# The modulation vectors as TensorE's weight, with eight of twelve pieces made between the tiles of the first norm

**Profiler page.** One profiled execution on the slowest core, in us unless ns is written; L12 is line 12 of the kernel. 1 busy time (PEld: TensorE's weight loads), 2 busy tenths in 40 slices (PEclk: granted clock), 3 DMA queues, 4 the chain that ended last, 5 costly groups with the idle time before them and its releaser, 6 DMA issues.

```text
span 2759.4 us, 33942 instructions; the slowest of 8 cores (2700.1 to 2759.4 us)
## 1 busy us (share of the span) xinstructions
PE 2006.5 (73%) x11101; PEld 1095.6 (40%) x11101; DVE 1352.1 (49%) x2362; ACT 1204.4 (44%) x2007; POOL 848.2 (31%) x678
## 2 busy tenths in 40 slices
PE   7977988886584895988878675594688898993000
PEld 7975433333343545433333343442344344441000
DVE  0014355537758674255545757687422222223777
ACT  0016365657866337155666867341122222222333
POOL 0000121114333140111204333132455555553443
PEclk9999999888796898999979887697799999997555
DMA  4454165742214357155681212453446564545887
GB/s 160 152 145 157 31 126 116 149 49 43 43 27 66 136 170 224 29 114 102 134 108 27 43 31 43 119 175 127 151 140 213 178 229 149 200 144 178 283 288 262
DMA packets 94012, 362.96 MB, mean 132 GB/s; under 512 B 30347, under 2 KB 30987, under 8 KB 79760
## 3 DMA queue, kind: packets, MB, share of 16 engines
q0 software_dynamic: 50720, 179.51, 28.0%
q1 hardware_dynamic: 43120, 181.28, 19.5%
HBM read 559.73 MB, written 133.69 MB: 251 GB/s over the span
## 4 chain that ended last, share of the span: by engine, by line
PE 55%; DVE 13%; ACT 13%; issue 9%; DMA 7%; another core or an unknown queue 1%; SPq 1%; DVEq 0%; POOL 0%; ACTq 0%; POOLq 0%
PE ps L1751 8%; PE ps L675 8%; PE ps L402 6%; PE ps L1758 6%; DMA yab<-ypair 4%; PE ps L1395 4%; PE ps L953 3%; PE ps L716 3%; PE ps L943 3%; PE ps L697 2%; PE ps L1420 2%; PE ps L649 2%; DVE ost L1895 2%; DVE P L814 2%; DVE lf L1177 1%
## 5 line engine op out<-in xcount | busy, mean ns | idle before, releaser
L1751 PE MATMUL ps<-W,hTb 128*128 128x512 bf16 x1264 | 307.3, 384 | 18.8 <-DVE hTb L1812 17.4
L675 PE MATMUL ps<-hT,wqk 128*128 128x512 bf16 x1024 | 242.4, 392 | 10.2 <-ACT hcT L466 6.7
L814 DVE SCALAR_TENSOR_TENSOR P<-ps,bias 128x256 f32<-128x256 f32 (+4 forms) x384 | 199.5, 570 | 83.4 <-PE ps L697 69.8
L1711 POOL DMA_INDIRECT W<-wbf,wid_u x158 | 159.1, 1007 | 216.3 <-PE ps L1751 144.3
L757 ACT ACTIVATE Pt<-P 128x768 bf16<-128x768 f32 (+2 forms) x192 | 163.7, 873 | 115.0 <-DVE P L814 113.4
L1801 ACT ACTIVATE yst<-ps 128x512 f32<-128x512 f32 x158 | 94.4, 597 | 261.6 <-PE ps L1758 184.1
L943 PE MATMUL ps<-hT,wq 128*128 128x512 bf16 x768 | 193.7, 412 | 14.3 <-ACT sig L1056 8.0
L1751 PEld LDWEIGHTS ps<-W,hTb 128*128 128x128 bf16 x1264 | 119.9, 99 | 158.7 <-issue 37.4
L1758 PE MATMUL ps<-W,uTb 128*128 128x512 bf16 x632 | 165.6, 385 | 14.4 <-DVE uTb L1820 7.7
L402 PE MATMUL ps<-scT,wst 128*128 128x3 f32 x768 | 164.0, 353 | 16.2 <-DMA wst<-w_mod 16.2
L402 PEld LDWEIGHTS ps<-scT,wst 128*128 128x128 f32 x768 | 163.9, 333 | 16.2 <-issue 16.2
(11 more groups left out here) (273 smaller groups left out, 4025.2 us busy)
## 6 DMA issues: line engine op xcount, KB each, us to landing
wbf<-w POOLq DMA_DIRECT2D x48, 1024.0 KB, 9.0
yab<-ypair SPq DMA_DIRECT2D x32, 1024.0 KB, 7.4
wst<-w_mod SPq DMA_DIRECT2D x12, 2048.0 KB, 8.2
bias<-biasg SPq DMA_DIRECT2D x16, 1408.0 KB, 12.9
xst<-x SPq DMA_DIRECT2D x32, 512.0 KB, 4.5
xres<-x SPq DMA_DIRECT2D x32, 512.0 KB, 5.5
x<-xres SPq DMA_DIRECT2D x32, 512.0 KB, 3.0
xt<-x SPq DMA_DIRECT2D x32, 512.0 KB, 8.3
```

Of the source, the lines that this page charges most:

```text
L675: i = pe.e.matmul(bank(6 + x), wqk[w][:, k, x * 128:(x + 1) * 128], hT[:, k, tsl], start=k == 0, stop=k == 7)
L814: i = e.scalar_tensor_tensor(dst, src, 0.125, bi, ALU.mult, ALU.add)
L1711: pool.e.indirect_dma_start(out=dst[n % NSTR][:], out_offset=None, in_=src, in_offset=bass.IndirectOffsetOnAxis(ap=wid_u[:, n:n + 1], axis ...
L1751: i = pe.e.matmul(bank(b_ + n % 2), hTb[n % 2][:, k, :], W13[n % NSTR][:, base_ + k * 512:base_ + (k + 1) * 512], start=k == 0, stop=k == 7)
```

**Starting point.**

- time, three runs: median 2776.52 us (2744.64 to 2803.89)
- profiled execution, its own time: 2760.89 us
- its span on the slowest core (core 3): 2759.4 us
- spans of all cores: 2700.1 to 2759.4 us
- PE busy / DVE / ACT / POOL: 73% / 49% / 44% / 31%
- mean granted TensorE clock, core 3: 0.869
- modulation matmuls (L402), 768 of them: 164.0 us busy

**Task.**

```python
mod = jax.nn.silu(c) @ w_mod[l] + b_mod[l]                 # c: (B, 1024), w_mod: 1024 x 6144
sh_a, sc_a, ga_a, sh_f, sc_f, ga_f = jnp.split(mod[:, None, :], 6, axis=-1)
mod_c = jax.nn.silu(c_ctx) @ w_mod[l] + b_mod[l]
csh_a, csc_a, cga_a, csh_f, csc_f, cga_f = jnp.split(mod_c, 6)
h = _rms(x, norm_mix[l]) * (1.0 + sc_a) + sh_a             # x: (B, 2048, 1024)
hc = _rms(xc, norm_mix[l]) * (1.0 + csc_a) + csh_a         # xc: (B, 256, 1024)
...                                                        # attention and recurrence on h and hc
x = x + ga_a * (jnp.concatenate([na_out, hg_out], axis=-1) @ w_out[l])
h = _rms(x, norm_ffn[l]) * (1.0 + sc_f) + sh_f
x = x + ga_f * _hier_moe(h, ...)
```

**Modification.** Each piece is now eight matmuls with the three vectors (128 x 3) as the weight and 512 columns of the matrix moving (`mod_pe`). The result is a row of 3 x 512; VectorE copies it to SBUF (`mod_row`), four small matmuls against the identity turn it (`mod_turn`), and one VectorE operation adds the bias into modT (`mod_add`). Pieces 0 to 3 are made ahead of the norm; pieces 4 to 11 are made within its loop for batch element 0, one behind every odd tile. Four piece buffers take pieces 0 to 3, and two of them serve the rest; they lie over buffers that the attention fills later, whose loads wait for the piece that was read there. The barrier between modulation and norm is gone: only the scale-and-shift operations wait for A_a. The vectors are loaded first, before the small constants. In the norm of both batch elements three PSUM pairs rotate where four did, because banks 6 and 7 now hold the modulation.

```diff
-        wst = [A.take("wst%d" % i, [128, 8, 512], F32) for i in range(2)]
...
+        wst = [A.take("wst0", [128, 8, 512], F32)]
...
+        wst.append(Arena(nc, "wst2", A.at).take("wst2", [128, 8, 512], F32))
         ropeC = A.take("ropeC_s", [128, SEQ], F32)
         ropeS = A.take("ropeS_s", [128, SEQ], F32)
+        wst.insert(1, Arena(nc, "wst1", A.at).take("wst1", [128, 8, 512], F32))
...
+        A1 = Arena(nc, "p1b", A.at)
+        junk1 = A1.take("junk1", [128, D], BF16)
+        Dm1 = [A1.take("Dm1_%d" % i, [128, 128], F32) for i in range(3)]
+        modrow = [A1.take("modrow%d" % i, [3, 512], F32) for i in range(2)]
...
+        wst.append(Arena(nc, "wst3", A.at).take("wst3", [128, 8, 512], F32))
...
+        def mod_load(sp, j):
+            w = j if j < 4 else j % 2
+            if j >= 4:
+                sp.wait_ge(*when(PE, "mod", j - 4 if j < 6 else j - 2))
+            sp.e.dma_start(out=wst[w][:].rearrange("p k n -> p (k n)"), in_=wmod_d[j]).then_inc(*done(WMOD[w], j))
+
         def p0_sp(sp):
+            sp.e.dma_start(out=scT[:], in_=cT_d).then_inc(*done(SCT, "all"))
+            for j in range(2):
+                mod_load(sp, j)
...
-            for j in range(12):
-                if j >= 2:
-                    sp.wait_ge(*when(PE, "mod", j - 2))
-                sp.e.dma_start(out=wst[j % 2][:].rearrange("p k n -> p (k n)"), in_=wmod_d[j]).then_inc(*done(WMOD[j % 2], j))
+            for j in range(2, 4):
+                mod_load(sp, j)
...
         def p0_act(act):
-            act.wait_ge(*when(CONST, "all"))
+            act.wait_ge(*when(SCT, "all"))
+            act.e.activation(scT[:], scT[:], AF.Silu).then_inc(*done(ACT, "scT"))
...
+        def mod_pe(pe, j):
+
+            w = j if j < 4 else j % 2
+            pe.wait_ge(*when(WMOD[w], j))
+            claim(pe, [6 + j % 2], (DVE, ("modrow", j)))
+            for k in range(8):
+                i = pe.e.matmul(bank(6 + j % 2)[0:3, :], scT[:, k, :], wst[w][:, k, :], start=k == 0, stop=k == 7)
+            i.then_inc(*done(PE, "mod", j))
+
+        def mod_turn(pe, j):
+            pe.wait_ge(*when(DVE, "modrow", j))
+            claim(pe, [6 + j % 2], (DVE, ("modT", j)))
+            for cc in range(4):
+                i = pe.e.matmul(bank(6 + j % 2)[:, cc * 3:(cc + 1) * 3], modrow[j % 2][:, cc * 128:(cc + 1) * 128], ident32[0:3, 0:3], start=True, stop=True)
+            i.then_inc(*done(PE, "modt", j))
+
+        def mod_row(dve, j):
+            dve.wait_ge(*when(PE, "mod", j))
+            if j >= 2:
+                dve.wait_ge(*when(PE, "modt", j - 2))
+            dve.e.tensor_copy(modrow[j % 2][:], bank(6 + j % 2)[0:3, :]).then_inc(*done(DVE, "modrow", j))
+
+        def mod_add(dve, j):
+            dve.wait_ge(*when(PE, "modt", j))
+            bm = bmodT[:, 4 * j:4 * j + 4].rearrange("p (c o) -> p c o", o=1).to_broadcast([128, 4, 3])
+            dve.e.tensor_tensor(modT[:, 4 * j:4 * j + 4, :], bank(6 + j % 2)[:, 0:12].rearrange("p (c n) -> p c n", n=3), bm, ALU.add).then_inc(*done(DVE, "modT", j))
 
         def p0_pe(pe):
             pe.wait_ge(*when(ACT, "scT"))
-            for j in range(12):
-                pe.wait_ge(*when(WMOD[j % 2], j))
-                claim(pe, [j % 8], (DVE, ("modT", j)))
-                pb = bank(j % 8)
-                for cc in range(4):
-                    for k in range(8):
-                        i = pe.e.matmul(pb[:, cc * 8:cc * 8 + 3], wst[j % 2][:, k, cc * 128:(cc + 1) * 128], scT[:, k, :], start=k == 0, stop=k == 7)
-                i.then_inc(*done(PE, "mod", j))
-            V.here(PE, "end", "p0")
+            for j in range(4):
+                mod_pe(pe, j)
+                if j == 1:
+                    pe.wait_ge(*when(CONST, "all"))
+                if j:
+                    mod_turn(pe, j - 1)
+            mod_turn(pe, 3)
 
         def p0_dve(dve):
...
+            for j in range(4):
+                mod_row(dve, j)
+                if j:
+                    mod_add(dve, j - 1)
+            mod_add(dve, 3)
+            dve.wait_ge(*when(DVE, "modT", 3))
             for n in range(3):
-                dve.e.scalar_tensor_tensor(A_a[:, :, n], modT[:, 8:16, n], 1.0, nmixT[:], ALU.add, ALU.mult).then_inc(*done(DVE))
-                dve.e.scalar_tensor_tensor(A_f[:, :, n], modT[:, 32:40, n], 1.0, nffnT[:], ALU.add, ALU.mult).then_inc(*done(DVE))
-            V.here(DVE, "end", "p0")
...
         def p1_sp(sp, b):
-            enter(sp, before(b))
+            if b:
+                enter(sp, ("p4", b - 1))
             for i in range(N1):
+                if b == 0 and (i < 2 or i >= 6 and i % 2 == 0 and i <= 16):
+                    mod_load(sp, 4 + i if i < 2 else 3 + i // 2)
...
                     act.wait_ge(*when(PE, "p1", b, t))
+                    act.wait_ge(*when(DVE, "A_a"))
...
+                if b == 0 and i >= 3 and i % 2 == 1 and i <= 17:
+                    mod_row(dve, 4 + (i - 3) // 2)
+                if b == 0 and i >= 4 and i % 2 == 0 and i <= 18:
+                    mod_add(dve, 4 + (i - 4) // 2)
+            if b == 0:
+                dve.wait_ge(*when(DVE, "modT", 11))
...
-                claim(pe, [2 * (t % 4), 2 * (t % 4) + 1], (DVE if t % 2 == 0 else ACT, ("p1h", b, t)))
+                claim(pe, [2 * (t % 3), 2 * (t % 3) + 1], (DVE if t % 2 == 0 else ACT, ("p1h", b, t)))
                 for k in range(8):
-                    i = pe.e.matmul(PS[t % 4][:, k * 128:(k + 1) * 128], xst[t % 4][:, k * 128:(k + 1) * 128], Dm1[t % 3][:], start=True, stop=True)
+                    i = pe.e.matmul(PS[t % 3][:, k * 128:(k + 1) * 128], xst[t % 4][:, k * 128:(k + 1) * 128], Dm1[t % 3][:], start=True, stop=True)
                 i.then_inc(*done(PE, "p1", b, t))
+                if b == 0 and t % 2 == 1 and t <= 15:
+                    mod_pe(pe, 4 + t // 2)
+                if b == 0 and t % 2 == 0 and 2 <= t <= 16:
+                    mod_turn(pe, 3 + t // 2)
...
         def na_sp(sp, b):
+            if b == 0:
+                sp.wait_ge(*when(PE, "mod", 2))
...
         def na_pool(pool, b):
-            enter(pool, before(b))
+            if b:
+                enter(pool, ("p4", b - 1))
+            else:
+                pool.wait_ge(*when(PE, "mod", 3))
```

More of the change, by code:

```diff
@@ L175, in program @@
         CONST, ID16 = sem("const_loaded", 16), sem("ident16_loaded", 16)
-        WMOD = [sem("wmod_loaded%d" % i, 16) for i in range(2)]
+        SCT, WMOD = sem("c_loaded", 16), [sem("wmod_loaded%d" % i, 16) for i in range(4)]
         XST = [sem("x_loaded%d" % i, 16) for i in range(4)]
@@ L224, in program @@
         base = G.at
-        A = Arena(nc, "p0", base)
-        wst = [A.take("wst%d" % i, [128, 8, 512], F32) for i in range(2)]
[L228 to L232, removed]
         A = Arena(nc, "p1", base)
         xst = [A.take("xst%d" % i, [128, D], F32) for i in range(4)]
-        junk1 = A.take("junk1", [128, D], BF16)
-        Dm1 = [A.take("Dm1_%d" % i, [128, 128], F32) for i in range(3)]
+        wst = [A.take("wst0", [128, 8, 512], F32)]
         A = Arena(nc, "mix", base)
@@ L244, in program @@
         t2 = [A.take("t2_%d" % i, [128, 512], F32) for i in range(2)]
+        wst.append(Arena(nc, "wst2", A.at).take("wst2", [128, 8, 512], F32))
         ropeC = A.take("ropeC_s", [128, SEQ], F32)
         ropeS = A.take("ropeS_s", [128, SEQ], F32)
+        wst.insert(1, Arena(nc, "wst1", A.at).take("wst1", [128, 8, 512], F32))
         qrot = [A.take("qrot%d" % i, [128, SEQ], BF16) for i in range(2)]
         krot = [A.take("krot%d" % i, [128, SEQ], BF16) for i in range(2)]
-        qraw = [A.take("qraw%d" % i, [128, SEQ], BF16) for i in range(2)]
+        A1 = Arena(nc, "p1b", A.at)
+        junk1 = A1.take("junk1", [128, D], BF16)
+        Dm1 = [A1.take("Dm1_%d" % i, [128, 128], F32) for i in range(3)]
+        modrow = [A1.take("modrow%d" % i, [3, 512], F32) for i in range(2)]
+        bmodT = A1.take("bmodT", [128, 48], F32)
+        qraw = [A.take("qraw%d" % i, [128, SEQ], BF16) for i in range(2)]
+        nmixT = A1.take("nmixT", [128, 8], F32)
+        nffnT = A1.take("nffnT", [128, 8], F32)
+        lbraw = A1.take("lbraw", [128, 16], F32)
+        scT = A1.take("scT", [128, 8, 3], F32)
+        assert A1.at <= A.at + 2 * 2 * LC + 128, (A1.at, A.at)
         kctx = [A.take("kctx%d" % i, [128, LC], BF16) for i in range(2)]
+        wst.append(Arena(nc, "wst3", A.at).take("wst3", [128, 8, 512], F32))
         Vo = A.take("Vo", [128, NT, 4, 192], BF16)
@@ L365, in claim @@
                 held[b_] = freed_by
+        def mod_load(sp, j):
[3 more added lines that the diff above has]
+            sp.e.dma_start(out=wst[w][:].rearrange("p k n -> p (k n)"), in_=wmod_d[j]).then_inc(*done(WMOD[w], j))
         def p0_sp(sp):
+            sp.e.dma_start(out=scT[:], in_=cT_d).then_inc(*done(SCT, "all"))
+            for j in range(2):
+                mod_load(sp, j)
```

(45 more changed lines are left out.)

**After the run.** Faster: a run takes 3.4% less time than it did.

The changed kernel takes 0.966 of the time of the kernel before (95% interval 0.958 to 0.974). 3.4% of the profiled 2760.9 us of before is 94 us. The other two took 2667.4 and 2668.1 us.

The account below looks back on a forecast made before the run. The prediction took DMA to bound the stretch before the attention, 39 MB at 226 GB/s in 172 us (by parts 150 to 175); attention at about 168 us gave 2776.5 - 82 = 2695 us, range 2660 to 2735 us.

Parts of the forecast that it names:

- The step that a matmul record costs 213 ns, the load of a 128 x 128 float32 weight: In the modulation block, each of 768 matmuls costs 213 ns, the load of a 128x128 float32 weight.
- The step that a piece with 512 moving columns takes 6.8 us: In the changed modulation, 0.85 us per matmul with 512 moving columns makes 6.8 us a piece, 82 us for twelve.
- The step that DMA bounds the stretch, 39 MB at 226 GB/s in 172 us: Before the attention, loading bounds modulation and first norm: 39 MB at the norm's 226 GB/s takes 172 us.
- The step that attention starts at about 168 us, 82 us earlier: After modulation and first norm, attention begins at about 168 us where it began at 250.5, 82 us earlier.
- The bounds of 11 to 14 us for a piece and two tiles: In the norm's loop, each of nine pairs of tiles takes 11 to 14 us, as a piece and two tiles are 3 MB.
- The step that everything behind it is unchanged, so that the gain stays: From the attention on, nothing changes or waits for what moved, so nearly all of the 82 us stays.
- The way to the other side: load, matmul and tiles one after the other, 2805 us: In the norm's loop, two buffers serialize 14, 6.8 and 7.8 us eight times: 279 us, 28 us later, 2805 us in all.

**Why the prediction was right, and where its steps were not.**

**The main cause.** The attention, the stage behind the norm, starts 96 us earlier (158.3 us and not 254.5, mean of the eight cores), and more than half of that comes from TensorE's clock in the modulation. Before, its 384 matmuls moved three columns each and ran at the low one of the two levels, 1.2 GHz, for 164 us, without any idle time. With 512 columns moving (the vectors as the weight) they run at 2.4 GHz but for the first microseconds. That part of the change alone brought the attention's start from 254.5 to 191.3 us. That it is the clock, and not the smaller number of weight loads, one run shows: with the matrix still the weight, all 128 x 128 weight loads kept, and only the moving vectors repeated to 126 columns, a weight load fell from 333 to 192 ns, the block from 164.0 to 91.2 us, and attention started at 187.6 us. The clock's own record agrees: in a stretch of that kernel at a granted clock of 0.50 a matmul record took 213 ns, as each of the 768 before, and behind a rise of the clock 111 ns. And with all of the change but the swap of the operands, the last piece of matmuls with three columns ran without a gap at a granted clock of 0.50 (from 200 us on). The rest of the change is worth 33 us on top of the swap, from 191.3 to 158.3; alone it brought 42.7 us (211.8), and the swap on top of that 53.5. So the share of the swap, and with it of the clock, is 53 to 63 us of 96, by the order in which the parts are added. What in the rest brings its 33 to 43 us (eight pieces between the norm's tiles, the dropped barrier, two more piece buffers, the earlier first loads) was not taken apart.

**The step that a matmul record costs 213 ns, the load of a 128 x 128 float32 weight.** It was wrong. The prediction found the same 213 ns as the duration of the norm's weight loads in the stretch of the norm and took the two for one cost. But that row gave a duration, and weight loads overlap; at the high level the records come every 111 to 124 ns. The block's 213 ns is the spacing at the low level. The sign was in the trace: the same weight load had a median of 333 ns in the modulation and 192 in the norm. The granted clock read 1.00 over the whole block only because the trace's record of the clock begins later, with a rise at 194.7 us. The Trainium skill (TensorE: Matmul & The Clock Gate, section "Wait — 56ns, not 53.3ns?") gives a start-to-start time of 106.7 ns for 128 moving columns at the low level and 55.6 ns at the high one. Twice these are 213.4 and 111.2 ns; if each float32 record stands for two such passes, the trace with 126 moving columns agrees (213 ns at a granted clock of 0.50, 7.14 us / 64 = 111.6 ns at the high level). With three moving columns the 213.5 ns (164.0 us / 768) are hardly the moving of the columns; they are the same as with 126, and that the 128 columns of each weight set them is likely, but not shown. The same page of the Trainium skill (section "What's actually happening") ties the level to how busy TensorE has been; here an engine that the profile shows busy without a gap stayed at the low level for 164 us, and the measurement decides.

**The step that a piece with 512 moving columns takes 6.8 us.** Right in size by luck: 7.0 us were measured, in two records of 0.44 us for each matmul at the high level. The estimate scaled a spacing of the low level, once for each matmul, and the two mistakes cancelled. The low level makes a spacing twice as long, and a matmul has two of them. The turn of each piece, 1.0 us and twelve in all, was not priced; it is 12.5 us of TensorE's time.

**The step that DMA bounds the stretch, 39 MB at 226 GB/s in 172 us.** Wrong. TensorE bounds it: from 52 to 153 us it had no idle time after the first wait, and a piece, its turn and two tiles take 6.96 + 0.98 + 3.96 = 11.9 us. The 226 GB/s, at a DMA share of 0.79, was not what the queues can give: the changed kernel reached 318 GB/s while the first pieces came in. The loads are next, though: with half of the matmuls of the pieces in the loop left out (28 us of work) attention came only 18.5 us earlier, and the DMA share was 1.00 at 312 GB/s.

**The step that attention starts at about 168 us, 82 us earlier.** It started at 158.3 us, 96 us earlier in the mean of the cores, and 94.4 us earlier between the slowest cores of the two traces (250.5 and 156.1). So the gain was mis-sized by 12 to 14 us. The bounds of 11 to 14 us for a piece and two tiles held 11.9 at their low end, but by TensorE's sum and not by the loads'.

**The step that everything behind it is unchanged, so that the gain stays.** Right in the mean: from the attention's start to the end the eight cores took 2471 us before and 2469 us after, the slowest ones 2508.9 and 2509.7. Single dies moved by 40 to 50 us either way. A kernel in which only the order and the PSUM banks of the modulation's matmuls were changed, and whose attention started as before, took 52 us more in all, so that the end result agrees this well is in part luck.

**The way to the other side: load, matmul and tiles one after the other, 2805 us.** It did not happen. Even with two buffers, the barrier kept and the vectors as the weight, a piece came every 8.4 us: the next load ran under the matmuls.

**The time.** 2695 us was forecast, 2730 us is the median of all four runs, and the two that the ratio counts took 2667 and 2668 us. The ratio of 0.966 makes about 94 us less, 12 more than forecast. The forecast was near because the rate assumed for the loads led to 168 us where TensorE's real sum led to 158, not because the bounding engine was named rightly.

**What to carry to other kernels.**

Where an engine is busy without a gap, compare the duration of one and the same instruction form (a weight load of one size) between stretches before taking its spacing for a cost: 333 against 192 ns gave the low clock away where the granted clock read 1.00. A granted clock of 1.00 ahead of the first event in the trace's record of the clock says nothing. A block of float32 matmuls with very few moving columns may gain as much from moving more of them, even useless ones, as from swapping the operands: 91 us with 126 columns, 99 us with the operands swapped and the results turned, 164 us with three columns. And a rate of loading read in one stretch is a floor for what the queues give, not a ceiling: 226 GB/s at a DMA share of 0.79 in the norm, 318 GB/s at 0.99 in the changed kernel. Even a share near 1 does not name one rate: the kernel before moved 184 GB/s at 1.03 from 190 to 200 us, where the first tiles of x and the attention's weights are loaded.

**What the runs showed of the hardware that was not expected.**

- TensorE stayed at the low level for 164 us of matmuls without idle time, 128 x 128 weights and three columns moving; the same with 126 columns rose to the high level 5.0 us after its first matmul, so that its first piece took 9.78 us and later ones 7.39 us.
- The profile's granted clock reads 1.00 up to the first event in its record of the clock, also where durations show the low level: up to 194.7 us in the kernel before, up to 22.6 us with 126 columns.
- Matmuls with three columns also slow what stands beside them: between the norm's tiles they took 142.2 us and not 164.0, while the norm's own rose from 38.0 to 57.1 us. The granted clock was 0.60 in that mix, so the one kind gained and the other paid.
- Small matmuls behind wide ones kept the high level: the turn, 3 x 128 weights and three columns, took 0.98 us for eight records, 123 ns each, with weight loads of 187 ns.
- One core's loads reached 312 to 318 GB/s over 40 to 85 us with all eight cores loading.
